# First mixture of experts: row loads issued by ScalarE's hardware queue instead of GpSimd's software queue

**Trace summary.** The page is one execution under the profiler, slowest core; times in us unless marked ns, Lnnn a source line. Parts: engine busy times, 40 slices in busy tenths (PEclk is TensorE's granted clock), DMA queues, the critical chain, the costliest instruction groups (busy, mean ns, idle before and its releaser), DMA issues.

```text
span 1480.8 us, 25078 instructions
## 1 busy us (share of the span) xinstructions
PE 1423.0 (96%) x10503; PEld 962.8 (65%) x10503; DVE 515.0 (35%) x1277; ACT 342.2 (23%) x782; POOL 121.3 (8%) x170
## 2 busy tenths in 40 slices
PE   7999999999899999999989999999899898899998
PEld 5887778876645667555458999999665685333332
DVE  1715416254454166165161111111065524122222
ACT  2322312224221132253140000001151424000000
POOL 0310100101410000220001000000211001000000
PEclk9999999999999999999999999999999999999999
DMA  9573944738957210649228899999784144999995
GB/s 292 160 244 98 309 140 129 229 114 280 278 180 256 86 58 29 229 143 344 91 113 298 317 399 401 401 401 400 264 319 168 58 178 178 411 421 420 420 421 233
DMA packets 174501, 366.83 MB, mean 248 GB/s; under 512 B 20461, under 2 KB 138984, under 8 KB 149712
## 3 DMA queue, kind: packets, MB, share of 16 engines
q1 hardware_dynamic: 157568, 323.23, 60.5%
q0 software_dynamic: 9872, 28.81, 6.0%
q10 hardware_dynamic: 6976, 13.59, 2.5%
HBM read 345.20 MB, written 20.40 MB: 247 GB/s over the span
## 4 chain that ended last, share of the span: by engine, by line
PE 84%; DVE 6%; ACT 4%; DMA 4%; issue 1%; POOL 1%; ACTq 0%; POOLq 0%; SPq 0%; DVEq 0%
PE ps_proj L701 28%; PE ps_outp L701 7%; PE ps_score L1393 6%; PE ps_outp L1393 6%; PE ps_proj L1393 6%; PE ps_outp L1485 4%; PE ps_score L1448 3%; PE ps_proj L1448 3%; PE ps_outp L1306 3%; PE ps_outp L1503 2%; PE ps_proj L820 1%; PE ps_score L870 1%; PE ps_proj L939 1%; PE ps_proj L1212 1%; DMA ring<-in_w_in 1%
## 5 line engine op out<-in xcount | busy, mean ns | idle before, releaser
L701 PE MATMUL ps_proj<-h_t,ring 128*128 128x256 f32 (+1 forms) x1168 | 315.1, 427 | 6.8 <-ACT h_t L2037 2.3
L701 PEld LDWEIGHTS ps_proj<-h_t,ring 128*128 128x128 f32 x1168 | 219.7, 190 | 94.9 <-issue 66.8
L701 PE MATMUL ps_proj<-ring,h_t 128*128 128x256 f32 x448 | 100.2, 381 | 0.5 <-ACT arena L2356 0.5
L701 PEld LDWEIGHTS ps_proj<-ring,h_t 128*128 128x128 f32 x448 | 84.2, 190 | 15.0 <-issue 4.1
L1847 ACT ACTIVATE arena<-ps_proj 128x512 f32<-128x512 f32 (+3 forms) x62 | 35.0, 567 | 237.5 <-PE ps_proj L701 217.5
L1393 PE MATMUL ps_proj<-ring,arena 128*32 128x128 f32 (+1 forms) x1440 | 81.9, 379 | 1.4 <-DVE arena L3059 1.4
L1393 PEld LDWEIGHTS ps_proj<-ring,arena 128*32 128x32 f32 x1440 | 80.9, 110 | 2.9 <-DVE arena L3059 1.8
L1393 PE MATMUL ps_outp<-ring,arena 128*32 128x384 f32 (+2 forms) x1200 | 81.2, 423 | 1.3 <-DVE arena L3071 1.3
L1393 PE MATMUL ps_score<-ring,arena 128*32 128x128 f32 (+1 forms) x1440 | 81.8, 380 | 0.0
L1393 PEld LDWEIGHTS ps_score<-ring,arena 128*32 128x32 f32 x1440 | 77.9, 110 | 2.3 <-issue 2.3
L1393 PEld LDWEIGHTS ps_outp<-ring,arena 128*32 128x32 f32 x1200 | 62.3, 110 | 15.0 <-DVE arena L3071 1.8
(11 more groups left out here) (438 smaller groups left out, 2067.6 us busy)
## 6 DMA issues: line engine op xcount, KB each, us to landing
ring<-in_exp_w SPq DMA_DIRECT2D x78, 1024.0 KB, 10.2
ring<-in_ada_w SPq DMA_DIRECT2D x48, 1024.0 KB, 6.5
ring<-in_output_blocks SPq DMA_DIRECT2D x42, 1024.0 KB, 10.7
ring<-in_w_in SPq DMA_DIRECT2D x30, 1024.0 KB, 6.7
arena<-in_exp_w SPq DMA_DIRECT2D x23, 1024.0 KB, 15.4
ring<-in_even_w_in SPq DMA_DIRECT2D x12, 1024.0 KB, 6.9
arena<-in_output_blocks SPq DMA_DIRECT2D x10, 1024.0 KB, 21.8
ring<-in_w_out SPq DMA_DIRECT2D x8, 1024.0 KB, 9.4
```

The costliest lines, as they stand in the source:

```text
L701: last = pe.matmul(out, w, a, start=(i == 0), stop=(i == len(pairs) - 1))
```

**Old kernel.**

| what | value |
|---|---|
| median of three runs | 1482.99 us (1481.72 to 1483.54) |
| the profiled execution's own time | 1482.44 us |
| its span | 1480.8 us |
| busy: PE / DVE / ACT / POOL | 96% / 35% / 23% / 8% |
| share of 16 DMA engines: q1 (SyncE) / q0 (GpSimd's software queue) / q10 (ScalarE) | 60.5% / 6.0% / 2.5% |
| first mixture, gate matmuls of expert 0 start | 777.20 us |
| the same of two successive experts in the loop | 913.80 and 931.20 us |
| median time from issue to landing of the row loads, whole span | 8.2 us |

**Reference program.**

```python
def moe(h, router_w, router_b, w1, w3, w2):
    ...
    comb = (jax.nn.one_hot(e_idx, N_EXPERTS, dtype=jnp.float32) * w[..., None]).sum(axis=1).astype(h.dtype)
    y = jnp.zeros_like(h)
    for e in range(N_EXPERTS):
        y = y + comb[:, e:e + 1] * ((jax.nn.silu(h @ w1[e]) * (h @ w3[e])) @ w2[e])
    return y
```

**Modification.** The row loads leave GpSimd's program and enter ScalarE's. ScalarE waits for the scatter and issues the load for expert 1 before its first silu; the load for expert 2 follows the stores of expert 0; in the loop the load for expert e + 2 stands between silu of e and the output copies of e - 1. One turn of ScalarE's loop is written out at the start and one at the end.

```diff
@@ ScalarE, the first mixture
+                def rows_load(e):
+                    act.dma_start(x_rows[0:cap, :], first_of(xrow_d, l, e)).then_inc(x_loaded, 16)
+
+                def next_rows_load(e):
+                    act.wait_ge(filled["turn"], m["turn"] + 2 * e)
+                    rows_load(e)
+
+                act.wait_ge(scattered, 32 * (T2 // P))
+                rows_load(1)
                 silu(0, True)
                 rows_out(0, True)
+                next_rows_load(2)
                 silu(1)
-                with act.Fori(2, EXPERTS) as e:
+                next_rows_load(3)
+                silu(2)
+                next_rows_load(4)
+                rows_out(1)
+                with act.Fori(3, EXPERTS - 2) as e:
+                    silu(e)
+                    next_rows_load(e + 2)
+                    rows_out(e - 1)
+                for e in (EXPERTS - 2, EXPERTS - 1):
                     silu(e)
                     rows_out(e - 1)
                 rows_out(EXPERTS - 1)
@@ GpSimd
                 pool.wait_ge(scattered, 32 * (4 * l + nb))
 
-                def rows_load(e):
-
-                    pool.dma_start(x_rows[0:CAP[l], :], first_of(xrow_d, l, e)).then_inc(x_loaded, 16)
-
-                if l == 0:
-                    rows_load(1)
-                    with pool.Fori(2, EXPERTS) as e:
-                        pool.wait_ge(filled["turn"], m["turn"] + 2 * e)
-                        rows_load(e)
```

**Estimate beforehand.** The prediction took TensorE to set the first mixture's time, with no loss in the loop. At the entry, 2.7 us for the late silu plus 1.6 us waiting for expert 2's rows gave 4.3 us: 1487.2 us, range 1484.0 to 1490.5.

**After the run.** About level: a run takes 0.35% more time than it did.

The changed kernel takes 1488.10 us, the median of seven runs (1485.26 to 1491.05), against 1481.72 us for the kernel before (seven runs, 1480.09 to 1483.54). The ratio, estimated from the runs and not the quotient of the two medians (1.0043), is 1.0035, 95% interval 1.0021 to 1.0049. So the kernel is slower, by 5.2 us at this ratio and by 6.4 us between the medians. The profiled execution took 1488.26 us at a span of 1486.7 us; before it was 1482.44 and 1480.8.

A forecast was written before the change was run, and what follows sets the result against it.

The forecast's parts named there:

- The late silu: Mixture entry: first silu runs after scatter wait, load issue and table load, so the product needing it starts 2.66 us late.
- The load behind the stores: Expert 2's row load, queued behind expert 0's two stores, lands 12.2 us after issue; TensorE waits 1.6 us.
- Nothing in the loop: First mixture's loop: experts stay 17.40 us apart on TensorE, row loads have almost a whole turn to land; no change.
- The way to end not slower: Mixture entry: table load stays ahead of the wait, second load lands in 6.8 us; only 1.4 us lost, 1484.4 us.

**Why the prediction was right in its total and not in its parts.**

The prediction was 1487.2 us, in a range of 1484.0 to 1490.5, slower by over 0.2% at 0.60; 1488.10 us were measured. The total came out near for a sum of which one term did not occur and another was missing, and that is luck. The base helped too: the sum put a loss of 4.3 us (2.7 for a late silu, 1.6 for a wait for expert 2's rows) on 1482.99 us, three runs, while the seven runs beside the changed kernel gave 1481.72 us, and the loss between the medians was 6.4 us.

**The main cause.** Moving the row loads into ScalarE's program puts two things in the wrong order at the entry into the mixture, and each alone costs microseconds: ScalarE waits for the scatter ahead of a silu that TensorE needs first, and the row load of expert 2 stands behind the stores of expert 0. With both orders mended, and all loads still on ScalarE's hardware queue, the kernel took 1482.34 us beside 1482.78 for the kernel before, a ratio of 1.0003 (0.9992 to 1.0014). With only the silu mended it took 1487.56 us, and with the wait alone put into the kernel before 1487.19 us, where the kernel before took 1481.55. In the changed kernel itself the first order is what is paid: 5.34 of the 5.95 us by which the stage from the first gate matmul to the last output product grew, 2.46 us of idling on TensorE and 2.88 us at a lower clock behind it. The other 0.6 us are waits for weights late in the loop.

**The late silu: right.** The prediction was that the first silu would follow scatter, issue and table load, and that the product which needs it would start 2.66 us late, at 790.65. It started at 790.65. That it agrees to the hundredth is luck, for the issue took 0.34 us and not 0.41; and as the first gate matmul itself ran 0.19 us later, the stage lost 2.47 us by it. With the row load ahead of the stores and three matmuls on constants in TensorE's gap, the late silu cost 2.26 us. The table load is its largest term, 1.28 us: it stands directly in front of the silu, and ran at 762.55 us in the kernel before and at 788.83 in the changed one, behind the wait.

**The clock: missing.** The sum stopped at TensorE's lost time and took its work afterwards at the old price. TensorE idled 3.18 us in place of 0.72; then its clock was granted at 0.50, 1.2 of 2.4 GHz, from 791.2 to 798.0 us. Three small transposes took 0.90 us in place of 0.55 and the output product 7.94 in place of 5.41: 0.35 + 2.53 = 2.88 us, more than the idle time itself (3.18 - 0.72 = 2.46 us). With matmuls on constants in the gap the clock stayed at 1.00 and the product took 5.41 us. The Trainium skill, in "TensorE: Matmul & The Clock Gate", Part 1, describes a gate of these two levels that activity opens and idleness closes; the trace of the changed kernel agrees, with 1.00 ahead of the gap and 0.50 behind it.

**The load behind the stores: right in kind, absent in the changed kernel.** The prediction was that the load of expert 2 would take 12.2 us behind the two stores, the time of a store of 96 KB, and TensorE wait 1.6 us for it. The load took 10.7 us, and the rows were there 0.2 us ahead of use. With the silu mended the wait appeared: 13.2 us to landing, 2.27 us of waiting. Ahead of the stores the same load landed in 8.1 us; on the software queue of the kernel before it took 10.3, and not the 6.8 that the prediction set beside the 12.2, which was the median of three loads. The Trainium skill, in "DMA: Bandwidth & Descriptors", Queues, rings and completion order, says that each DMA engine takes the descriptors of one ring in order; the trace agrees, by 13.2 against 8.1 us.

The delay at the entry does not hide the wait by making TensorE late, for it moves the load's issue as much: TensorE wanted the rows 10.9 to 11.0 us after the issue in all four kernels with the load behind the stores. What changed is how long the load took. It was 13.2 us when issued 5.1 us after the first of four weight transfers that SyncE issues as the first row load lands, with the silu mended; 12.7 at 8.0 us, with the table loaded ahead; 11.5 at 9.8 us, with six matmuls in the gap; and 10.7 at 10.4 us, in the changed kernel. The waits were 2.27, 1.76, 0.50 and 0 us. So the two losses do not add: the later the output product ended, the less was left of the wait. That the load lands sooner because less of those weights is still under way fits the four kernels, but no run tests it.

**Nothing in the loop: missed by 0.6 us.** The prediction was that the loop would cost nothing. The experts follow each other as before, 17.40 us apart, and the row load has room. But TensorE's weight loads wait 0.7 us in all for expert weights late in the loop of the changed kernel, and not at all in the kernel before. Such waits came to 0.2 and 0.4 us in two other kernels with the loads on ScalarE's queue, to 0.7 in two more and to nothing in one; none in the kernel that left the loads with GpSimd and only had the wait. What sets them is open, and a price of this size for the hardware queue is not ruled out. The term was taken as zero and is about 0.6 us of the stage here.

**The way to end not slower** was that the table load stays ahead of the wait and the load lands in 6.8 us, 1484.4 us. With the table loaded ahead by hand the kernel took 1486.59 us: the clock fell behind a gap of only 1.29 us, and TensorE then waited 1.76 us for the rows.

One thing stays open: with the silu alone mended the profiled execution lost 2.91 us in this stage, but the other three runs lost 5.4 to 7.6 us in all, and no trace shows the difference. Where the wait alone was put into the kernel before, a trace does show such a rest: 3.69 us were lost in the stage and 2.0 us far behind it, with a granted clock of 0.50 from 1165 to 1170 us against 1.00 in the kernel before. So the stage lengths carry the account more firmly than the times of a few runs.

**What to carry to other kernels.**

When an issue moves to another engine, check its wait against everything that stands behind it in that engine's program, the automatic table load too, and the transfer against what stands ahead of it in its queue; here two lines in another order were worth the whole 5 us. Price a new gap on TensorE with its aftermath: the work behind it may run at half clock, and lose as much again (2.9 us behind 2.5 us of idling here). When undoing one delay brings out another, as the mended silu brought out 2.3 us of waiting for rows, only the kernel with both undone settles the cause.

**What was not expected of the hardware.**

The clock did not follow the length of one gap. It fell to 0.50 after gaps of 3.18, 2.93 and 1.29 us ahead of the small transposes, and stayed at 1.00 through one of 2.27 us, waiting for expert 2's rows. What decides between them is open. What the gap costs also varies: the output product behind it took 7.94, 6.88 and 7.09 us.

A table load cost its 1.28 us and no more: it started at 788.83 and the silu behind it at 790.12 us.
